# Encoder layer with a bidirectional recurrence: which projections stand in the state pass and which in the output pass

### What does this kernel compute?

```python
# per core: one batch element, x (2048, 1024)
x = layer_norm(x, ln_emb_g, ln_emb_b)
proj = x @ w_in[l]
na_q, na_k, na_v, hg_q, hg_i, hg_og, hg_ff, hg_fb, mem_q, gates = jnp.split(proj, ...)
y_na = neighbourhood_attention(...)
y_hg = hgrn2_bidirectional(hg_q, hg_i, hg_og, hg_ff, hg_fb, lb_fwd, lb_bwd, norm_g)
y_mem = memory_attention(...)
merged = g_na * (y_na @ w_na) + g_hg * (y_hg @ w_hg) + g_mem * (y_mem @ w_mem)
x = layer_norm(ALPHA * x + merged @ w_out, ln1_g, ln1_b)
x = layer_norm(ALPHA * x + square(relu(x @ w_ff1)) @ w_ff2, ln2_g, ln2_b)

def hgrn2_bidirectional(hq, hi, hog, hf_fwd, hf_bwd, lb_fwd, lb_bwd, norm_g):   # 4 heads of 128
    q = silu(hq); v = hi
    # forget of each direction: f = lb + (1 - lb) * sigmoid(hf), k = (1 - lb) * sigmoid(-hf), g = log f
    o = hgrn2_scan(q, k_f, v, g_f) + flip(hgrn2_scan(flip(q), flip(k_b), flip(v), flip(g_b)))
    o = o * rsqrt(mean(square(o), axis=-1) + RMS_EPS)
    return o * norm_g * silu(hog)

# hgrn2_scan, one direction, in chunks of 64 tokens; b = cumsum(g) inside the chunk
# a[t, s] = sum_k q[t, k] * exp(b[t] - b[s]) * k[s, k]   for s <= t
# o = a @ v + (q * exp(b)) @ state
# state = exp(b_last) * state + (k * exp(b_last - b))^T @ v
```

### What does the change do?

The backward forget of the next head is projected in the state pass instead of the output pass, and three of the four pieces of this head's gate go to the output pass. The first two key transposes of a head are both done in the output pass of the head before. On ScalarE all eight logarithms of the next head stand at the start of the output pass, and the gate is evicted in it. On VectorE the scans of the next head stand between the masks rather than before them, and the queries are made two per step of the state pass, in steps 3 and 4 (5 and 6 in the first head).

```diff
--- before.py
+++ after.py
@@ -411,22 +411,23 @@
 
         def hg_alpha(h):
             q, og = four(HGQ, h), four(HGO, h)
+            if h < 3:
+                f, g = four(HGF, h + 1), four(HGB, h + 1)
             if h == 0:
-                v, f = [("p", "v", 0, n) for n in v_order[10:]], four(HGF, 1)
+                v = [("p", "v", 0, n) for n in v_order[10:]]
                 return (v[0:2] + [("T", 1), ("KV", 0), v[2], ("KV", 1)] + v[3:6] + [("KV", 2), q[0], ("KV", 3), q[1], ("T", 2),
-                        q[2], ("KV", 4), q[3], f[0], ("KV", 5), f[1], f[2], ("T", 3), ("KV", 6), f[3], og[0], ("KV", 7)]
-                        + og[1:])
-            head = [q[0], ("T", 1), ("KV", 0), q[1], ("yT", 2), ("KV", 1), q[2], ("KV", 2), ("yT", 3), q[3], ("KV", 3)]
+                        q[2], ("KV", 4), q[3], f[0], ("KV", 5), f[1], f[2], ("T", 3), ("KV", 6), f[3], g[0], ("KV", 7)]
+                        + g[1:] + og[0:1])
+            head = [("KV", 0), q[0], ("yT", 2), ("KV", 1), q[1], ("KV", 2), ("yT", 3), q[2], q[3], ("KV", 3)]
             if h < 3:
-                f = four(HGF, h + 1)
-                return head + [f[0], ("T", 2), f[1], ("KV", 4), f[2], ("KV", 5), ("T", 3), f[3], ("KV", 6), og[0],
-                               ("KV", 7)] + og[1:]
+                return head + [f[0], ("T", 2), f[1], ("KV", 4), f[2], ("KV", 5), ("T", 3), f[3], ("KV", 6), g[0], g[1],
+                               ("KV", 7), g[2], g[3], og[0]]
             mt = four("mt", 3)
             return (head + [mt[0], ("T", 2), mt[1], ("KV", 4), mt[2], mt[3], ("KV", 5), ("T", 3), og[0], ("KV", 6), og[1],
                             og[2], ("KV", 7), og[3]] + four("mk", 3) + [("p", "mv", 3, 0), ("p", "mv", 3, 1)])
 
         def hg_beta(h):
-            return four(HGB, h + 1) if h < 3 else [("p", "mq", 3, n) for n in range(16)]
+            return four(HGO, h)[1:] if h < 3 else [("p", "mq", 3, n) for n in range(16)]
 
         v_order = [x for n in range(8) for x in (n, 15 - n)]
         hg_first = four(HGF, 0) + four(HGB, 0) + [("p", "v", 0, n) for n in v_order[:10]]
@@ -926,16 +927,16 @@
                 for m in range(8):
                     if m + 1 < 8:
                         hg_A(h, m + 1)
-                    if h < 3 and m < 4:
-                        hg_proj(HGB, h + 1, m)
+                    if h < 3 and m < 3:
+                        hg_proj(HGO, h, m + 1)
                     hg_O(h, m)
                     if h == 3:
                         hg_proj("mq", 3, 2 * m)
                         hg_proj("mq", 3, 2 * m + 1)
                     if m in (4, 5):
                         hg_yT(h, m - 4)
-                    if m == 6 and h < 3:
-                        hg_T(h + 1, 0)
+                    if m >= 6 and h < 3:
+                        hg_T(h + 1, m - 6)
             hg_yT(3, 2)
             hg_yT(3, 3)
 
@@ -1162,7 +1163,7 @@
                 act.wait_ge(p_kv, 8 * h + 2 * (b - 1))
                 copy(ktok[b % 2].rearrange("p a n -> p (a n)"), bank(5).bitcast(BF16), a_T)
 
-            def hg_norm(h, b):
+            def hg_sq(h, b):
 
                 B = 4 * h + b
                 bk = bank(6 + b % 2)
@@ -1170,6 +1171,10 @@
                 for q in range(4):
                     act.go(e.activation(out=junk[:, q, :], in_=bk[:, q * 128:(q + 1) * 128], func=AF.Square,
                                         accum_out=ssq[B % 2][:, q:q + 1]), a_sq if q == 3 else None)
+
+            def hg_rms(h, b):
+
+                B = 4 * h + b
                 act.wait_ge(a_sq, B + 1)
                 act.go(e.activation(out=rsd[B % 2], in_=ssq[B % 2], func=AF.Ln, bias=epsrms[:, 0:1], scale=1.0 / 128.0),
                        a_rl1)
@@ -1200,39 +1205,41 @@
             hg_ktok(0, 0)
             for h in range(4):
                 if h >= 1:
-                    hg_norm(h - 1, 3)
+                    hg_sq(h - 1, 3)
+                    hg_rms(h - 1, 3)
                 for x in hg_alpha(h):
                     if x[0] == "T":
                         hg_ktok(h, x[1])
-                    elif x[0] == "p":
+                    elif x[0] == "p" and (x[1] != HGO or h == 3):
                         hg_evict(x[1], x[2], x[3])
-                        if x[1] == HGF and x[3] == 3:
-                            for qr in range(4):
-                                hg_G(h + 1, 0, qr)
                 if h < 3:
+                    for d in range(2):
+                        for qr in range(4):
+                            hg_G(h + 1, d, qr)
+                    hg_sq(h, 0)
+                    hg_rms(h, 0)
                     hg_X(h + 1, 0, 0)
+                    for n in range(4):
+                        hg_evict(HGO, h, n)
                     hg_X(h + 1, 0, 1)
-                    for n in range(4):
-                        hg_evict(HGB, h + 1, n)
-                    hg_G(h + 1, 1, 0)
-                    hg_G(h + 1, 1, 1)
-                    hg_norm(h, 0)
-                    hg_G(h + 1, 1, 2)
-                    hg_G(h + 1, 1, 3)
+                    hg_sq(h, 1)
+                    hg_rms(h, 1)
+                    hg_X(h + 1, 1, 0)
                     hg_E(h + 1, 0, 0)
-                    hg_X(h + 1, 1, 0)
-                    hg_norm(h, 1)
                     hg_X(h + 1, 1, 1)
                     hg_E(h + 1, 0, 1)
                     hg_E(h + 1, 1, 0)
                     hg_E(h + 1, 1, 1)
-                    hg_norm(h, 2)
                     hg_ktok(h + 1, 0)
+                    hg_sq(h, 2)
+                    hg_rms(h, 2)
+                    hg_ktok(h + 1, 1)
                 else:
                     for b in range(4):
                         for n in range(4 * b, 4 * b + 4):
                             hg_evict("mq", h, n)
-                        hg_norm(h, b)
+                        hg_sq(h, b)
+                        hg_rms(h, b)
 
             def mem_exp(k):
                 act.wait_ge(p_ms, 2 * k + 2)
@@ -1442,29 +1449,31 @@
                         hg_on(h - 1, 3)
                     if h >= 1 and s in (1, 2):
                         hg_y(h - 1, s + 1)
-                    if h >= 1 and 3 <= s < 7:
-                        hg_qt(h, (s - 3) // 2, (s - 3) % 2)
-                    if h == 0 and s >= 6:
-                        hg_qt(0, s - 6, 0)
-                        hg_qt(0, s - 6, 1)
-                if more:
-                    hg_scan(h + 1, 0, 0)
-                    hg_scan(h + 1, 0, 1)
+                    if s in ((3, 4) if h >= 1 else (5, 6)):
+                        for j in range(2):
+                            hg_qt(h, s - (3 if h >= 1 else 5), j)
                 for m in range(8):
                     hg_mask(h, m)
                     if more and m in (1, 2):
-                        hg_kt(h + 1, 0, m - 1)
+                        hg_scan(h + 1, 0, m - 1)
                     if m == 3:
+                        if more:
+                            hg_scan(h + 1, 1, 0)
                         hg_on(h, 0)
-                    if more and m in (3, 4):
-                        hg_scan(h + 1, 1, m - 3)
+                    if more and m == 4:
+                        hg_kt(h + 1, 0, 0)
+                        hg_scan(h + 1, 1, 1)
                     if m == 5:
                         hg_y(h, 0)
+                        if more:
+                            hg_kt(h + 1, 0, 1)
                         hg_on(h, 1)
-                    if more and m in (5, 6):
-                        hg_kt(h + 1, 1, m - 5)
+                        if more:
+                            hg_kt(h + 1, 1, 0)
                     if m == 6:
                         hg_y(h, 1)
+                    if more and m == 7:
+                        hg_kt(h + 1, 1, 1)
                 hg_on(h, 2)
             hg_y(3, 2)
             hg_on(3, 3)
```

### Where does the old version spend its time?

How to read it: one execution, slowest core, us unless ns; L and a number is a source line. 1 busy time by engine, 2 the same in 40 slices (tenths; PEclk the granted TensorE clock), 3 DMA queues, 4 the chain that set the end, 5 groups by cost and what they waited for, 6 DMA issues and landing times.

```text
span 1408.7 us, 19019 instructions; the slowest of 8 cores (1398.6 to 1408.7 us)
## 1 busy us (share of the span) xinstructions
PE 1264.3 (90%) x7608; PEld 609.9 (43%) x7608; DVE 784.5 (56%) x1275; ACT 531.4 (38%) x930; POOL 270.7 (19%) x244
## 2 busy tenths in 40 slices
PE   0898999988686869899999999798999999999996
PEld 0444555443333334454444444344444444444442
DVE  1861111157585865254544454898637466463798
ACT  0444777565656563472222222343130211203100
POOL 0007151014151424014444443000000000000000
PEclk9999999999898989999999999999999999999998
DMA  9521004011010143185333341803342322130122
GB/s 192 174 65 40 14 28 61 1 16 23 8 23 9 16 87 64 24 175 99 64 87 70 64 94 32 193 1 59 61 60 30 50 41 30 30 60 1 45 90 105
DMA packets 43080, 84.09 MB, mean 60 GB/s; under 512 B 2672, under 2 KB 25584, under 8 KB 41968
## 3 DMA queue, kind: packets, MB, share of 16 engines
q0 software_dynamic: 30480, 39.85, 19.4%
q1 hardware_dynamic: 12512, 43.03, 9.3%
HBM read 110.66 MB, written 12.06 MB: 87 GB/s over the span
## 4 chain that ended last, share of the span: by engine, by line
PE 67%; DVE 18%; ACT 6%; DMA 4%; issue 4%; POOL 1%; SPq 0%; DVEq 0%; POOLq 0%; ACTq 0%
PE pp L1036 15%; PE pp L997 12%; PE pp L1047 10%; PE pp L1002 6%; PE pp L820 4%; DVE big L1306 4%; PE pp L743 3%; ACT big L1057 3%; DVE big L1498 3%; PE pp L712 3%; PE pp L740 2%; PE pp L817 2%; PE pp L755 2%; DMA big<-x 2%; PE pp L716 2%
## 5 line engine op out<-in xcount | busy, mean ns | idle before, releaser
L1057 ACT ACTIVATE big<-pp 128x512 f32<-128x512 f32 (+4 forms) x610 | 387.6, 652 | 658.2 <-PE pp L1036 266.4
L1306 DVE TENSOR_TENSOR big<-pp,big 128x512 f32<-128x512 f32 (+2 forms) x496 | 321.0, 655 | 329.0 <-ACT big L1057 131.3
L1036 PE MATMUL pp<-big 128*128 128x512 bf16 x1024 | 225.4, 381 | 0.0
L1047 PE MATMUL pp<-big 128*128 128x512 bf16 x1024 | 222.3, 379 | 0.0
L997 PE MATMUL pp<-big 128*128 128x512 bf16 x768 | 181.4, 379 | 1.2 <-ACT big L1057 1.2
L1047 PEld LDWEIGHTS pp<-big 128*128 128x128 bf16 x1024 | 100.2, 98 | 120.9 <-issue 0.2
L1036 PEld LDWEIGHTS pp<-big 128*128 128x128 bf16 x1024 | 100.1, 98 | 119.0 <-issue 1.6
L820 PE MATMUL pp<-big 128*128 128x512 bf16 x512 | 128.6, 402 | 7.2 <-ACT big L1057 7.2
L997 PEld LDWEIGHTS pp<-big 128*128 128x128 bf16 x768 | 75.1, 98 | 91.8 <-issue 1.4
L1002 PE MATMUL pp<-big 128*128 128x512 bf16 x384 | 98.5, 379 | 0.0
L630 POOL TENSOR_TENSOR big<-big 128x512 bf16<-128x512 f32 (+1 forms) x64 | 79.0, 1255 | 58.1 <-DVE big L1401 58.0
(11 more groups left out here) (104 smaller groups left out, 1226.3 us busy)
## 6 DMA issues: line engine op xcount, KB each, us to landing
big<-x SPq DMA_DIRECT2D x32, 512.0 KB, 5.1
big<-w_ff POOLq DMA_DIRECT2D x16, 1024.0 KB, 9.4
y<-big SPq DMA_DIRECT2D x23, 512.0 KB, 2.7
big<-w_mg POOLq DMA_DIRECT2D x8, 768.0 KB, 9.3
big<-lnp SPq DMA_DIRECT2D x8, 512.0 KB, 13.2
big<-w_hgs POOLq DMA_DIRECT2D x16, 256.0 KB, 5.8
big<-nab SPq DMA_DIRECT2D x8, 448.0 KB, 3.9
big<-y SPq DMA_DIRECT2D x7, 512.0 KB, 16.9
```

Of the source, the lines that this page charges most:

```text
L1036: pe.go(e.matmul(out=bk, lhsT=w1[g % 2][:, kc, fb * 128:(fb + 1) * 128], rhs=x1T[:, kc, tb * 512:(tb + 1) * 512], start=(kc == 0), stop=(k ...
L1047: pe.go(e.matmul(out=bk, lhsT=hT[g_ % 3][:, fb, i * 128:(i + 1) * 128], rhs=w2[g_ % 3][:, fb, hf * 512:(hf + 1) * 512], start=(g_ == g and ...
L1057: act.go(e.activation(out=out, in_=in_, func=func, scale=scale), s)
L1306: dve.go(e.tensor_tensor(out=out, in0=in0, in1=in1, op=op), s)
```

### What were the times without the change?

| what | value |
|---|---|
| median time of 3 runs | 1410.45 us (lowest 1409.7) |
| the profiled execution | 1409.88 us, span of its slowest core 1408.7 us |
| PE busy | 1264.3 us, 90% of the span |
| DVE busy | 784.5 us, 56% |
| ACT busy | 531.4 us, 38% |
| POOL busy | 270.7 us, 19% |

### What was predicted before the run?

The prediction took the state pass as packed on VectorE and TensorE, the output pass as a chain with holes. About 7 us saved per head, 21 us over three transitions, gave 1410.5 - 21 = 1389 us, range 1378 to 1401.

### Faster or slower?

The edit saved 0.99% of the run time.

The changed kernel took 1396.24 us (median of 4 runs, 1393.8 to 1399.8), the kernel before 1410.45 us: a ratio of 0.9901, 95% interval 0.9872 to 0.9929. That is 14.2 us less. Times are compared between fast runs only: a fourth run of the kernel before, at 1546.64 us, fell in the chip's slow state (with it the median is 1411.0 us). First the spans and busy times of the page, for the slowest core (now core 0; before it was core 7).

A forecast was written before the change was run, and what follows sets the result against it.

The forecast's parts named there:

- three transitions: Passages from one head to the next: about 7 us saved in each, 21 us in all.
- Two holes: Output pass: TensorE waits 5.0 us behind scans ahead of the first mask; VectorE idles 8.9 us before the first normalisation.
- An output pass of about 32 us: Output pass of a head with a next head: from 40.2 us to about 32 us, by walking the new orders.
- About two table loads less per head: ScalarE: the change removes about two table loads of 1.28 us per head.
- The state pass longer by 1 to 2.5 us: State pass: two more projections before its last state product, 3.8 us of TensorE, of which 1 to 2.5 us show.
- The new wait for the gate's eviction: Output pass: the fourth gate projection waits for the first gate's eviction, about 10 us into the pass.
- The last head put at no change: Last head of the recurrence: no next forget, so no saving counted there.

### Why was the prediction right, and where it missed?

The forecast was 1389 us with a range of 1378 to 1401, from 21 us gained in three transitions between heads and nothing lost elsewhere. Measured: 1396.2 us after 1410.45, ratio 0.9901 (0.9872 to 0.9929), so 14.2 us. The time lies in the range; the missing third is the last head.

**The main cause of the gain** is the output pass of heads 0 to 2. Cut at TensorE's first in-chunk product, the output parts of these heads fell from 117.2 to 94.5 us in sum. Two holes are gone from them: four scan pieces ahead of VectorE's first mask, behind which TensorE had waited 5.0 us, and a wait of 8.88 us ahead of the first normalisation, for ScalarE's evictions and logarithms of the second forget.

**The three transitions, 7 us each and 21 us in all: right in the sum, in part by luck.** From the first state of a head to that of the next, heads 0 to 2 took 210.9 us before and 190.0 us after, 20.9 us less. But heads 1 and 2 gave 6.0 and 6.4 us and head 0 gave 8.5. Of these, 5.2 us lie in head 0's state part and are a gain that the forecast did not name: there ScalarE's forward logarithms had stood ahead of gate evictions, and TensorE had waited 5.08 us for one of them.

**An output pass of about 32 us: 33.3 to 33.5 us measured, from 40.2.** The holes were those named. About two table loads less per head is right too: the slowest core's trace has 23 where it had 29, for three transitions.

**The state pass longer by 1 to 2.5 us: 0.8 us by VectorE's states (27.7 to 28.5), but 3.4 to 3.5 us up to TensorE's first in-chunk product (27.0 to 30.5 and 30.4).** The two more projections show almost in full. The rest of their cost stands at the start of the output pass, where VectorE's first mask waits 2.45 us for TensorE. This term was under-sized, and the output pass paid for it.

**The new wait for the gate's eviction: right, and somewhat dearer.** The eviction was put about 10 us into the pass and began 12.0 us into it (475.40, in the pass that begins at 463.4). TensorE waits 4.33 us for it, and the next projection takes 3.20 us at low clock instead of 1.89. With the first gate piece evicted ahead of the logarithms, heads 0 to 2 took 182.5 instead of 190.0 us, in one run.

**The last head put at no change because it has no next forget: wrong, by 6.7 us.** It took 84.3 instead of 77.6 us. The change to VectorE's order, two of the products that make the queries in one step so that the next forget can be evicted early, is made in the last head too, where nothing needs it. Its state pass has memory transposes in place of some projections, so TensorE has less to do between key products; on core 0 it waited 2.05 us for states and then worked two projections in 5.31 us, at a mean granted clock of 0.70, where 3.63 us is usual. With the queries of this head alone spread again it took 79.6 us: 4.7 of the 6.7 us, and 3.8 of the 4.7 us that its state part had grown by. With the second key transpose and the query projection back in their places it took 83.3 us, a step too small for the scatter of its cores (82.1 to 85.6 us in the changed kernel). So some 2 us stay open. In the output part of this head the granted clock has a median of 0.98 over the cores before, and of 0.93 in the changed kernel, with the queries spread or not. Why it is lower there was not found, and part of it can be scatter: this part runs from 47.7 to 54.0 us over the cores of the kernel before.

**How far the two holes hang together.** With only VectorE's forward scans moved between the masks, heads 1 and 2 took 64.6 us each, about 3.5 us less than before. The first head took 2.7 us more, and heads 0 to 2 together 206.5 us instead of 210.9. With all of the change but the forward scans ahead of the masks they took 209.3 us, and with both 190.0. The 209.3 has trouble of its own in it: logarithms that start with the output pass make scans ahead of the masks wait 3.19 us, so the new ScalarE order needs the new VectorE order, and what the second hole is worth by itself was not measured. The whole kernel with the scans ahead took 1417.0 us, ratio 1.0038 (1.0026 to 1.005), slower than before the change. With the second transpose and the key products put back as before, heads 0 to 2 took 194.4 us in one run, so that part carries 4.4 of the 20.9 us.

In these traces a mask that is ready waits behind a scan that is not, as each engine works its own order. The Trainium skill, page "PSUM — Partial Sum Buffer", section "Engine vs sequencer instructions", says the same of VectorE, ScalarE and GpSimd: their queues are strict FIFO. The trace agrees: with the scans ahead, TensorE had written the products for the first masks by 478.7 us, and the masks began at 483.8 us, behind the four scans.

### What carries over to other kernels?

In a pass where several engines take turns, walk the chain of each order and look for all holes in it, as their gains do not add up one by one: in heads 1 and 2 one hole closed alone gave 3.5 us each, the rest of the change without it nothing, and both 6.0 and 6.4 us. Look at the first and the last iteration by themselves, as their orders differ. When an order is changed so that a buffer comes free earlier, leave it as it was in the iteration that has no successor: here the last head gave back 6.7 of 20.9 us, and 4.7 of these with that order. Time per iteration, read at one marker instruction on all cores, resolved steps of 1 to 5 us in heads 0 to 2, whose cores mostly agree within 1 us, that whole times with a scatter of 2 to 6 us did not. In the last head, whose cores differ by 4 us, it resolved no more than the largest step.

### What did the runs show of the hardware?

A switch of ScalarE's table cost 1.28 us for the load and next to nothing more. In the changed kernel's output pass an eviction begins at 463.88 and lasts 0.60, the load runs from 464.50 for 1.28 us, and the first logarithm begins at 465.80. The Trainium skill, page "ScalarE: Activation LUTs", section "What ACT_TABLE_LOAD costs", gives 1283 ns for the load, which the trace shows too, and a drain of about 1380 ns more, 2.66 us for a switch; here the engine went from the eviction's end to the first logarithm in 1.32 us. Page and trace differ, and the measurement decides: the load alone.

On core 0 of the changed kernel a wait of 4.33 us on TensorE was followed by a projection of 3.20 us, with a mean granted clock of 0.59 from 476.0 to 479.3 us; most of it ran at the lower of the clock's two levels, its weight loads 0.43 us apart. A wait of 2.05 us was followed by two projections in 5.31 us together, with 0.70 from 515.6 to 521.3 us. Uninterrupted, at 1.00, the higher level, one took 1.89 us and two took 3.63 us. From 511.0 to 515.6 us, the shorter wait included, the clock was still 1.00, with TensorE busy for 2.59 of 4.60 us. With this wait removed the two took 3.63 us again, so it cost 1.68 us more than its own length.
